# Tiles of x issued behind the first queries, a shared-rate transfer model behind the instruction orders, and another order of MLP slices in even layers

### What is the reference?

```python
for l in range(DEPTH):
    mod = silu_c @ w_mod[l] + b_mod[l]
    sh1, sc1, g1, sh2, sc2, g2 = [m[:, None, :] for m in jnp.split(mod, 6, axis=-1)]
    hx = modulate(rms_norm(x, norm1_g[l]), sh1, sc1)
    if l % 2 == 0:      # pooling || windowed attention over context keys and a band of +-128 tokens
        hc = modulate(rms_norm(xc, norm1_g[l]), sh1c, sc1c)
        out_x, out_c = even_mixer(hx, hc, ...)
    else:               # pointwise + GLU, depthwise conv of width 31, LayerNorm, swish, pointwise
        out_x = conformer_conv(hx, ...)
    x = x + g1 * out_x
    x = x + g2 * sq_relu_mlp(modulate(rms_norm(x, norm2_g[l]), sh2, sc2), mlp_w1[l], mlp_w2[l])
    # the context stream xc is updated alike in layers 0 and 1
return rms_norm(x, final_g)

def sq_relu_mlp(h, w1, w2):
    return jnp.square(jax.nn.relu(h @ w1)) @ w2     # hidden width 4096
```

### What does the change do?

Three things. The model's transfers have now a share of DMA time each (`DMA`), are served in order within a queue, and two queues with work in flight get half the rate each; a transfer is done 1.6 us (`LANDS`) after its last byte. Tiles 1 and 2 of x are issued behind other units. In even layers the MLP takes slice 0 of all tiles but the last, then slice 1 of these, then both slices of the last; the odd layers keep their order. The wait of `dn` on the previous `fi`, on the same engine, is added to the program.

```diff
@@ -67,7 +67,11 @@
 def mlp_seq(l):
 
     tl = tiles_of(l)
-    return [(e, t) for t in tl for e in range(2)] + [(e, t) for e in range(2, 8) for t in tl]
+    if l % 2 == 0:
+        first = [(e, t) for e in range(2) for t in tl[:-1]] + [(e, tl[-1]) for e in range(2)]
+    else:
+        first = [(e, t) for t in tl for e in range(2)]
+    return first + [(e, t) for e in range(2, 8) for t in tl]
 
 
 SEQ = [mlp_seq(l) for l in range(DEPTH)]
@@ -535,7 +539,7 @@
 
 
 EVEN_BLOCKS = [(l, b) for l in (0, 2) for b in q_blocks(l)]
-X_BEHIND = {1: ("mod", 0, 3), 2: ("Q", 0, CTX, 3), 3: ("Q", 0, 0, 3)}
+X_BEHIND = {1: ("Q", 0, CTX, 0), 2: ("Q", 0, 0, 0), 3: ("Q", 0, 0, 3)}
 
 
 def banks_of(u):
@@ -582,7 +586,8 @@
               "dn": 0.7, "fi": 0.7, "O": 0.75, "A": 0.7, "w4": 1.25, "By": 0.45, "lnv": 2.1, "lnp": 1.4, "C": 0.75},
       "POOL": {"nm": 1.31, "load": 0.85, "consts": 3.0, "taps": 1.7},
       "SP": {"x": 0.4, "pwf": 0.4, "rope": 0.8, "zero": 9.0, "A": 0.4, "ld": 1.5, "fo": 0.4}}
-LANDS = {"x": 8.0, "pwf": 2.0, "rope": 3.5, "zero": 3.0, "A": 1.9, "ld": 3.3, "fo": 3.0, "load": 10.0, "consts": 3.0, "taps": 3.0}
+DMA = {"x": 8.4, "pwf": 1.1, "rope": 2.1, "zero": 1.0, "A": 0.6, "ld": 2.3, "fo": 2.1, "load": 7.2, "consts": 3.0, "taps": 0.9}
+LANDS = 1.6
 SMALL = {"s1", "s2", "K", "Q", "V", "O", "st", "nm", "sq", "Ag", "A", "B", "S", "C", "lnp"}
 TABLE_OF = {"st": 1, "sc": 1, "rc": 1, "lnr": 1, "Ag": 2, "lnp": 3}
 SIGNAL = 0.2
@@ -604,6 +609,11 @@
     if u[0] in SMALL and tile_of(u) == CTX:
         us = 0.55 * us + (0.05 if eng != "PE" else 0.0)
     return us
+
+
+def dma_work(u):
+    half = (u[0] == "x" and u[1] == CTX) or (u[0] in ("A", "ld") and tile_of(u) == CTX) or (u[0] == "load" and slot_of(u[1])[1] == 1)
+    return DMA[u[0]] * (0.5 if half else 1.0)
 
 
 class Plan:
@@ -624,7 +634,8 @@
         gives = {}
         events, n_ev = [(0.0, 0, None, None)], 0
         free_at = {e: 0.0 for e in QUEUES}
-        landed = {"SP": 0.0, "POOL": 0.0}
+        flying = {"SP": deque(), "POOL": deque()}
+        moved = 0.0
         table = 0
         left = sum(len(q) for x in heads.values() for q in x.values())
         scores = {l: sum(1 for x in STEPS if x[0] == l) for l in (0, 2)}
@@ -650,6 +661,21 @@
             first = min(events)
             events.remove(first)
             now, _, e, u = first
+
+            while moved < now and any(flying.values()):
+                part = 1.0 / sum(1 for q in flying.values() if q)
+                step = min([now - moved] + [q[0][0] / part for q in flying.values() if q])
+                moved += step
+                for q in flying.values():
+                    if q:
+                        q[0][0] -= step * part
+                        if q[0][0] < 1e-6:
+                            n_ev += 1
+                            events.append((max(moved + LANDS, now), n_ev) + q.popleft()[1])
+            moved = now
+            if any(flying.values()):
+                part = 1.0 / sum(1 for q in flying.values() if q)
+                events.append((now + min(q[0][0] / part for q in flying.values() if q), -1, None, None))
             if u is not None:
                 done[(e, u)] = now
                 for what, b, x in gives.get((e, u), ()):
@@ -722,12 +748,10 @@
                     gives.setdefault(("ACT", u), []).append(("tmp", b, u))
                 free_at[e] = now + us
                 end = now + us + SIGNAL
-                if u[0] in LANDS and e in landed:
-                    if u[0] in ("load", "x"):
-                        landed[e] = max(landed[e], now) + LANDS[u[0]]
-                        end = max(landed[e], now + LANDS[u[0]]) + 1.0
-                    else:
-                        end += LANDS[u[0]]
+                if u[0] in DMA and e in flying:
+                    flying[e].append([dma_work(u), (e, u)])
+                    events.append((now + us, -1, None, None))
+                    continue
                 n_ev += 1
                 events.append((now + us, -1, None, None))
                 events.append((end, n_ev, e, u))
@@ -1356,6 +1380,8 @@
                     l, b = u[1:]
                     pd = PS[PLAN.bank[("pv", l, b, 0)][1]]
                     e.wait_ge(pe["pv"], NTH[("pv", l, b, len(key_blocks(b)) - 1)])
+                    if NTH[u] > 1:
+                        e.wait_ge(dve["fi"], NTH[u] - 1)
                     e.wait_ge(act_init, 2 + l // 2)
                     e.scalar_tensor_tensor(DN[:, :].rearrange("p (c q) -> p c q", c=4), pd.rearrange("p (c q) -> p c q", c=4), 1024.0,
                                            SINK[:, 0:4].unsqueeze(2).broadcast_to([128, 4, 128]), ALU.mult, ALU.add).then_inc(dve["dn"], 1)
```

### Where does the old version spend its time?

How to read it: one execution, slowest core, us unless ns; L and a number is a source line. 1 busy time by engine, 2 the same in 40 slices (tenths; PEclk the granted TensorE clock), 3 DMA queues, 4 the chain that set the end, 5 groups by cost and what they waited for, 6 DMA issues and landing times.

```text
span 3233.9 us, 52515 instructions; the slowest of 8 cores (3202.4 to 3233.9 us)
## 1 busy us (share of the span) xinstructions
PE 3009.8 (93%) x18160; PEld 1408.4 (44%) x18160; DVE 1893.2 (59%) x2896; ACT 1182.7 (37%) x1738; POOL 257.1 (8%) x262
## 2 busy tenths in 40 slices
PE   2888999999999879999999989999999988999997
PEld 1333454554544334454454333444444433444443
DVE  1444555666674557656667554556666556766666
ACT  3635621111474445111126547211116545511113
POOL 1401410000000000100000003100000000000000
PEclk7989999999999999999999999999999999999999
DMA  9373057431224574672131120467132367132212
GB/s 168 72 122 53 15 78 105 66 52 27 54 50 106 118 131 64 98 110 35 27 53 21 21 47 1 73 98 117 27 49 41 98 125 131 14 53 40 40 27 104
DMA packets 210971, 220.79 MB, mean 68 GB/s; under 512 B 13088, under 2 KB 183584, under 8 KB 210720
## 3 DMA queue, kind: packets, MB, share of 16 engines
q0 software_dynamic: 143136, 147.97, 30.6%
q1 hardware_dynamic: 67584, 69.47, 8.3%
HBM read 347.96 MB, written 17.40 MB: 113 GB/s over the span
## 4 chain that ended last, share of the span: by engine, by line
PE 80%; DMA 8%; DVE 4%; issue 3%; ACT 3%; SPq 2%; POOL 0%; DVEq 0%; ACTq 0%; POOLq 0%
PE ps L952 28%; PE ps L960 28%; PE ps L1079 5%; PE ps L1070 4%; PE ps L1106 3%; DMA gscratch<-gst 3%; PE ps L1089 2%; PE ps L1002 2%; PE ps L972 2%; PE ps L981 2%; DMA g<-gscratch 2%; PE ps L1038 1%; SPq L1499 1%; DMA wr<-w_mod 1%; PE ps L1053 1%
## 5 line engine op out<-in xcount | busy, mean ns | idle before, releaser
L960 PE MATMUL ps<-hid,wr 128*128 128x512 bf16 (+1 forms) x4608 | 968.3, 367 | 9.0 <-DVE hid L1252 5.3
L952 PE MATMUL ps<-H,wr 128*128 128x512 bf16 (+1 forms) x4608 | 970.0, 367 | 3.4 <-ACT RB L1131 3.4
L1258 DVE SCALAR_TENSOR_TENSOR X<-ps,MODV,X 128x512 f32<-128x512 f32 (+1 forms) x1152 | 798.3, 718 | 115.7 <-PE ps L960 56.7
L1131 ACT ACTIVATE RB<-ps 128x512 f32<-128x512 f32 (+1 forms) x576 | 328.6, 572 | 1331.2 <-PE ps L952 1316.0
L1252 DVE TENSOR_TENSOR hid<-RB 128x512 bf16<-128x512 f32 (+1 forms) x576 | 382.5, 667 | 580.2 <-ACT RB L1131 570.4
L960 PEld LDWEIGHTS ps<-hid,wr 128*128 128x128 bf16 x4608 | 447.3, 98 | 496.8 <-issue 17.2
L952 PEld LDWEIGHTS ps<-H,wr 128*128 128x128 bf16 x4608 | 448.5, 98 | 490.7 <-issue 7.0
L1079 PE MATMUL ps<-H,wr 128*128 128x512 bf16 (+1 forms) x1152 | 245.4, 369 | 3.5 <-DMA wr<-pw 2.2
L1172 ACT ACTIVATE P<-ps 128x1024 bf16<-128x1024 f32 x160 | 162.7, 1017 | 144.8 <-PE ps L1038 144.6
L1136 ACT ACTIVATE H<-X 128x1024 bf16<-128x1024 f32 (+1 forms) x164 | 156.4, 996 | 116.2 <-DVE X L1266 53.3
L1089 PE MATMUL ps<-g,w 128*32 128x512 bf16 (+1 forms) x2304 | 142.2, 394 | 55.6 <-DMA g<-gscratch 55.0
(11 more groups left out here) (99 smaller groups left out, 1888.1 us busy)
## 6 DMA issues: line engine op xcount, KB each, us to landing
wr<-w POOLq DMA_DIRECT2D x64, 1024.0 KB, 10.3
wr<-w_mod POOLq DMA_DIRECT2D x48, 1024.0 KB, 9.2
g<-gscratch SPq DMA_DIRECT2D x256, 135.0 KB, 3.8
wh<-pw POOLq DMA_DIRECT2D x22, 512.0 KB, 6.2
X<-xT SPq DMA_DIRECT2D x4, 2048.0 KB, 16.3
wr<-pw POOLq DMA_DIRECT2D x8, 1024.0 KB, 9.1
gscratch<-gst SPq DMA_DIRECT2D x64, 128.0 KB, 1.9
outT<-outb SPq DMA_DIRECT2D x16, 512.0 KB, 2.9
```

The source lines that it names most:

```text
L952: mm = e.matmul(ps[0][:, 0:n], w[:, c, hc * 128:(hc + 1) * 128], H[:, c, t0:t0 + n], start=c == 0, stop=c == 7)
L960: mm = e.matmul(ps[0][:, 0:n], w[:, c, oc * 128:(oc + 1) * 128], HID[i % 2][:, c, 0:n], start=c == 0, stop=c == 3)
L1131: e.activation(RB[r][:, 0:n], PS[PLAN.bank[u][0]][:, 0:n], AF.Relu).then_inc(act["s1"], 1)
L1258: e.scalar_tensor_tensor(x, PS[PLAN.bank[u][0]][:, 0:n], gate(l, 1, oc, s), x, ALU.mult, ALU.add).then_inc(dve["s2"], 1)
```

### What were the times without the change?

| | us |
|---|---|
| time, median of 3 runs | 3236.7 (3233.8 to 3239.12) |
| the profiled execution's own time | 3235.56 |
| its span on the slowest core, 5 | 3233.9 (cores: 3202.4 to 3233.9) |
| TensorE matmuls busy | 3009.8 (93%) |
| VectorE busy | 1893.2 (59%) |
| ScalarE busy | 1182.7 (37%) |
| GpSimd busy | 257.1 (8%) |

### Did it help?

The kernel now needs 1.1% less time.

| | before | after |
|---|---|---|
| time, median, us | 3237.55 (3233.8 to 3239.12) | 3203.74 |
| ratio to before | | 0.9891, 95% interval 0.9868 to 0.9915 |
| spans of the 8 cores, us | 3202.4 to 3233.9 | 3166.1 to 3196.4 |

The kernel became about 35 us faster, 1.09%.

What follows compares the result with a forecast made beforehand. The prediction took the kernel as bound by TensorE, busy 3009.8 of 3233.9 us, with the change acting where it idles. From 3236.7 it took 12 us for the start and 7 for the MLP order: 3218 us, range 3206 to 3232.

Steps and rivals of the forecast that it cites:

- Step 1: At the start, tile 1's statistics precede the context's queries in TensorE's program, so it stands still 12.90 us; queries begin at 77.84.
- Step 2: At the start, issuing tile 1 behind the context's first query product starts the queries near 62 us, a lead of 16 us.
- Step 3: Of the 16 us lead at the start, 12 us are kept; tile 0 and the context cover tile 1's later issue.
- Step 4: In even layers, slice 0 of other tiles first fills waits around the last output projection: 6 us layer 2, about 1 layer 0.
- the rest of the new orders: Rival: reordering elsewhere wants an item before its later-issued tile lands, eating the lead: 3243 us; slower given 0.06.

### Why was the prediction right in direction and too small?

**The main cause is the transfer model that makes the orders, and the sum had no term for it beyond the start.** With the model alone, x's tiles and the MLP order as before, the kernel took 3209.2 us, 0.9938 of before (0.9918 to 0.9957): 20 of the 35 us. On the mean of the eight cores it was 31.2 us of the whole change's 41.4. The forecast was 3218 us with 3206 as the lower end; 3203.7 was measured, ratio 0.9891 (0.9868 to 0.9915).

**Step 1, "tile 1's statistics stand ahead of the queries and hold TensorE for 12.90 us": right.** After the change the queries start at 61.5 us instead of 77.8 and the first product of probabilities and values comes 16.2 us earlier.

**Step 2, "issuing tile 1 later brings the gain": wrong.** With the places of x changed and nothing else, the first such product came 17.3 us earlier and the kernel took 0.9992 of before (0.9974 to 1.0009). With everything changed but the places of x, it took 0.9874 (0.9857 to 0.9890), no worse than the full change. The new model puts the queries before tile 1's statistics in either case. With tile 1's transfer beside the query weights TensorE waits 2.33 us for them, and the first such product comes 8 us later than with the full change; at the end of layer 0's MLP nothing of this is left.

**Step 3, "12 of 16 us are kept": too small, and for the wrong reason.** At the end of layer 0's MLP the changed kernel is 19.4 us ahead, where the sum has 12 and 1 for the MLP order. The places of x alone kept 4.3 us there, and the model alone had 16.1. A lead at the start isn't kept by itself: with x's places alone TensorE's idle time rose from 14.4 to 17.5 us between 150 and 240 us, and on the way into the MLP from 4.7 to 9.2. The new orders instead cut it, over layer 0's attention, 85 to 395 us, from 38.8 to 30.7. Which part of the model does this is not settled; the shared rate isn't it, as without it the lead at this place was 20.1 us.

**Step 4, "the MLP order is worth 7 us, nearly all in layer 2": right.** Alone it gave 0.9980 of before (0.9968 to 0.9992), 6 us; its mean lead was 10.6 us, of which 8.2 arose between the end of layer 1's MLP and that of layer 2's. The waits of 3.48 and 3.70 us around layer 2's last output projection are gone. TensorE's idle time from 2000 to 2480 us (mean of the cores) fell from 9.1 to 3.5 us with this order alone; in the full change it is 7.2, as 4 us of waits for modulation weights are new there.

**The step that failed: the rest of the new orders was taken for a risk and not for a term.** The sum has nothing for the convolutions, and over layers 1 and 3 the changed kernel gains 15.5 us of mean lead, 6.0 from the end of layer 0's MLP to that of layer 1's and 9.5 from the end of layer 2's MLP on. The page of before had 55.0 us of waits for the convolutions' input, the second largest wait of TensorE, and a model that planned this transfer at a fixed time. Out to scratch and back took 6.5 us where no weights moved and 10.3 where they did; the old model plans 7.5 us always. Its orders put some 10 to 20 us of other TensorE work between an input's last writer and its product, the last tile of a layer aside, which also has to cover the engines in between, and beside the slabs that was too little. After the change the wait is 30.6 us, and TensorE's idle time over the two convolutions is 44.8 us for 61.6 (mean of the cores). By layer, idle time fell by 8.7 us in layer 1 and 8.1 in layer 3, which agrees with the leads within the 4 us that a lead of one execution is good to.

The Trainium skill, page DMA: Bandwidth & Descriptors, section Issuing engines are not separate DMA queues, says that transfers started by different engines run on the same 16 DMA engines and interleave. This trace agrees: the same 135 KB load landed in 3.0 us with the other queue silent and in 5.0 with weights in flight.

**Is it the shared rate, or only a longer time?** Both were tried. The changed kernel with the shared rate taken out of the model took 1.0022 of before (1.0008 to 1.0037), with 56.8 us of waits for the convolution's input: its plan of 6.1 us is the shortest of all. The old model with 2 us added to that one transfer, at all times, took 3214.6 and 3214.9 us (the kernel before took 3235.4 to 3246.5 on that chip), with waits of 32.1 us, and gained 23 us of mean lead behind layer 0's MLP, more than the new model's 15. What fits all four plans is how far the planned time falls short of the 10.3 us where slabs move: by 4.2 us without the shared rate, 2.8 in the old model, 1.3 with the shared rate and 0.8 with the longer input, with 57.9, 48.2, 34.0 and 37.3 us of waits for the depthwise products (mean of the cores). The shared rate is one way to get there, and necessary in the new model; it isn't shown to be better than a constant with a margin. Where in layer 1 the slabs stream it did more (a wait of 5.7 us for 12.9 before and 11.5 with the constant), elsewhere less. What can be said against chance is that the places of x and the MLP order, each alone, left the convolutions' waits within 4 us of before; a third model with other small errors was not run.

**A part of the gain is less busy time, and the clock is the likely cause.** The mean core has 10 us less busy time with the same matmuls. TensorE's granted clock has two levels here, 1.2 and 2.4 GHz. After the wait of 12.90 us in the kernel before, eight products of 512 columns took 3.57 us at a granted clock of 0.50; at the full clock eight such take 1.89. From 60 to 80 us, where the kernel before waits so, the mean clock of the cores was 0.59 with 6.8 us of work, and after the change 0.88 with 16.8. Over the span the lower level was on record for 142 us before and for 99 after, and TensorE was busy in 97 and 68 of these. The 29 us less at 1.89 in place of 3.57 make 14 us, an estimate from these rows; 10 were measured, and no run changes the clock alone. The Trainium skill, page TensorE: Matmul & The Clock Gate, section HAM oscillation — how this bites in real kernels, prices all throttled time at one half of itself, which would be an estimate of 22 us for the 44 us less. The measured 10 us are less than that: TensorE had nothing to do in a third of those 44 us.

### What carries over to other kernels?

Where a model makes the orders, a change of its durations is a change of every stage: look up the largest wait on the page that the model's number touches, and give it a term. In an in-order program, plan a transfer at what it takes while others are in flight, since a short plan cost waits here and one that was 3 us too long in quiet stretches cost nothing that shows. And a lead at the start is worth only what is left at the next stage that has its own limit, so price it there: of 17.3 us one change kept 4.3 by the end of the first layer.

### What did the runs show of the hardware?

From issue to landing, the 135 KB load from scratch went from 3.0 to 5.0 us, and the 128 KB store from 2.2 to 4.0, when 1024 KB slabs ran on the other queue; the slabs took 14.1 us there, for a median of 10.3 over the kernel before. In the changed kernel beside slabs the load took 4.1 and the store 6.2 us. With these transfers, and the slabs with them, planned at full rate (6.1 us out and back) and not at half (9.0 us beside slabs), the kernel was 1.3% slower.
